# Attention weighs V in column halves of the array, with separate ones matmuls for the softmax sums

### What does this kernel compute?

```python
u = rms_norm(h, norm_mix[l])
q, k, v, xl, gl = jnp.split(jnp.einsum('bsd,de->bse', u, w_in[l]), splits, axis=-1)
q = apply_axial_rope(rms_norm(q, q_norm[l]), cos, sin)      # 8 heads of 64
k = apply_axial_rope(rms_norm(k, k_norm[l]), cos, sin)      # 2 heads of 64
s = jnp.einsum('bkgqd,bksd->bkgqs', qblk, kt) * scale       # no mask, 2048 keys
p = jax.nn.softmax(s, axis=-1)
attn_out = jnp.einsum('bkgqs,bksd->bkgqd', p, vt)
# group B: conv, gates and scans over xl, gl -> lru_out
mixed = concat([rms_norm(attn_out, ...), rms_norm(lru_out, ...)])
h = h + jnp.einsum('bse,ed->bsd', mixed, w_out[l])
u = rms_norm(h, norm_ffn[l])
ff = silu(u @ w_gate) * (u @ w_up)
h = h + ff @ w_down
```

### Which lines change?

V is kept as 128 columns for each key chunk (both heads side by side) instead of two copies of 64 columns and a column of ones. Two steps are weighed at a time. Head 0 is multiplied with V's columns 0 to 63 and lands in partitions 0 to 63 of bank 4, head 1 with columns 64 to 127 and lands in partitions 64 to 127 of it. Four matmuls with a 32-column block of ones put the sums of the two heads and two steps into the four 32-partition strips of bank 5; VectorE adds the even and the odd steps' sums later. VectorE's copy of head 1's V (ev1) is gone; the copy of a finished block out of PSUM becomes two copies of 128x512. The scheduler has other ranks, delays, pace and spare banks, and so gives another order.

```diff
-    "pv": ("PE", 0.45),
+    "pv": ("PE", 0.8),
...
-EARLY = 54
+EARLY = 48
-SWITCH = 1.3
+SWITCH = 0.897
-RELEASE_EARLY = 2.945
-PACE = 8.622
+RELEASE_EARLY = 2.378
+PACE = 5.757
-PACE_FROM = 122
+PACE_FROM = 125
-CAST_AT = 150.0
+CAST_AT = 172.5
-WORTH = 0.3
+WORTH = 0.35
-SPARE = {'pj': 1, 'xss': 1, 'gate': 0}
+SPARE = {'pj': 2, 'xss': 1, 'gate': 0}
-FEAR = 0.803
+FEAR = 0.923
...
             add("exp", s, si)
-            add("pv", s, si)
+            if si % 2:
+                add("pv", s, si)
...
-                    mm(bank(4)[0:65, :], lhsT=V0[s][:, kc, :], rhs=Pb[i % NPB][:, 0:512], start=kc == 0, stop=kc == 15)
-                    mm(bank(5)[0:65, :], lhsT=V1[s][:, kc, :], rhs=Pb[i % NPB][:, 512:1024], start=kc == 0,
-                       stop=kc == 15).then_inc(weighed, 1)
+                    for e in range(2):
+                        for u in range(2):
+                            mm(bank(4)[64 * u:64 * u + 64, :], lhsT=V[s][:, kc - 1 + e, 64 * u:64 * u + 64],
+                               rhs=Pb[(i - 1 + e) % NPB][:, 512 * u:512 * u + 512], start=kc - 1 + e == 0, stop=kc - 1 + e == 15)
+                    for e in range(2):
+                        for u in range(2):
+                            part = 64 * e + 32 * u
+                            ins = mm(bank(5)[part:part + 32, :], lhsT=ones_bf[:, 0:32],
+                                     rhs=Pb[(i - 1 + e) % NPB][:, 512 * u:512 * u + 512], start=kc == 1, stop=kc == 15)
+                    ins.then_inc(weighed, 2)
...
-                    q.wait_ge(weighed, i - NPB + 1)
+                    q.wait_ge(weighed, ((i - NPB) | 1) + 1)
...
-                    q.at(engine.tensor_copy(out=osb[n % 2][0:65, :], in_=bank(4, 1024)[0:65, :])).then_inc(o_out, 1)
+                    q.at(engine.tensor_copy(out=osb[n % 2], in_=bank(4))).then_inc(o_out, 1)
+                    engine.tensor_copy(out=osm[n % 2], in_=bank(5)).then_inc(o_out, 1)
...
-                    q.at(engine.reciprocal(out=smb[m % 2], in_=smb[m % 2])).then_inc(sum_inv, 1)
+                    t = smb[m % 2]
+                    q.at(tt(out=t[:, 0, :], in0=t[:, 0, :], in1=t[:, 1, :], op=ALU.add)).then_inc(sum_all, 1)
+                    q.wait_ge(sum_all, m + 1)
+                    q.at(engine.reciprocal(out=t[:, 0, :], in_=t[:, 0, :])).then_inc(sum_inv, 1)
```

More of the change, by code:

```diff
@@ L96 @@
     "xss": ("PE", 0.22), "pj": ("PE", 1.75), "qy": ("PE", 0.22), "qz": ("PE", 0.45), "score": ("PE", 0.36),
-    "pv": ("PE", 0.45), "gate": ("PE", 0.22), "mss": ("PE", 0.22), "hss": ("PE", 0.22), "out": ("PE", 1.75),
+    "pv": ("PE", 0.8), "gate": ("PE", 0.22), "mss": ("PE", 0.22), "hss": ("PE", 0.22), "out": ("PE", 1.75),
     "gu": ("PE", 1.75), "dn": ("PE", 2.4),
@@ L101 @@
     "hsq": ("ACT", 0.59), "gt": ("ACT", 0.6),
-    "u": ("DVE", 0.72), "ev1": ("DVE", 0.4), "qm": ("DVE", 1.42), "rot": ("DVE", 0.72), "o": ("DVE", 1.25),
+    "u": ("DVE", 0.72), "qm": ("DVE", 1.42), "rot": ("DVE", 0.72), "o": ("DVE", 1.25),
     "sums": ("DVE", 0.3), "tap": ("DVE", 1.6), "gx": ("DVE", 1.6), "rx": ("DVE", 1.3), "scan": ("DVE", 2.45),
@@ L111 @@
 }
-RANK = {'xss': 0, 'pj': 6.5, 'qy': 0, 'qz': 0, 'score': 1, 'pv': 3, 'gate': 2, 'mss': 0, 'hss': 0, 'out': 4, 'gu': 6, 'dn': 5, 'xsq': 3, 'xr': 1, 'ev': 1, 'qr': 0, 'exp': 2, 'tanh': 2, 'decay': 2, 'root': 2, 'mr': 2, 'hr': 0, 'hsq': 3, 'gt': 1, 'u': 1.5, 'ev1': 4, 'qm': 0, 'rot': 0, 'o': 0, 'sums': 0, 'tap': 3, 'gx': 3, 'rx': 3, 'scan': 1, 'lro': 5, 'att': 3, 'msq': 2, 'mnm': 0, 'ra': 1, 'hadd': 1, 'u2': 1, 'gs': 0, 'ff': 0, 'hd': 0, 'st': 0, 'tap0': 1, 'cast': 1, 'square': 1, 'both': 1, 'wcast': 2, 'hs': 0, 'x': 2, 'rope': 0, 'q': 0, 'os': 0, 'rs': 0, 'cl': 0, 'zg': 0, 'lrs': 0, 'rec': 0, 'res': 0, 'attl': 0}
+RANK = {'xss': 0, 'pj': 6.5, 'qy': 0, 'qz': 0, 'score': 2, 'pv': 3, 'gate': 2, 'mss': 2, 'hss': 0, 'out': 5, 'gu': 6, 'dn': 5, 'xsq': 3, 'xr': 1, 'ev': 1, 'qr': 0, 'exp': 2, 'tanh': 2, 'decay': 2, 'root': 1, 'mr': 4.5, 'hr': 0, 'hsq': 3, 'gt': 1, 'u': 1.5, 'qm': 0, 'rot': 0, 'o': 0, 'sums': 0, 'tap': 3, 'gx': 3, 'rx': 3, 'scan': 1, 'lro': 5.5, 'att': 3, 'msq': 2, 'mnm': 0, 'ra': 0, 'hadd': 1, 'u2': 0.5, 'gs': 0, 'ff': 0, 'hd': 0, 'st': 0, 'tap0': 1, 'cast': 3, 'square': 1, 'both': 0, 'wcast': 0, 'hs': 0, 'x': 0, 'rope': 0, 'q': 0, 'os': 0, 'rs': 1, 'cl': 0, 'zg': 0.5, 'lrs': 0, 'rec': 1, 'res': 0, 'attl': 0}
 KB = {"x": 512, "rope": 512, "q": 128, "os": 256, "rs": 16, "cl": 512, "zg": 512, "lrs": 256, "rec": 512, "res": 2048,
@@ L154, in all_items @@
             add("ev", g, pos)
-            if pos == 1:
-                add("ev1", g, 1)
             if pos in QK:
@@ L252, in after @@
         return [("u", g, 7)]
-    if kind in ("ev", "qy", "qr", "qm", "qz", "rot", "st", "ev1") and item[2] in QK:
+    if kind in ("ev", "qy", "qr", "qm", "qz", "rot", "st") and item[2] in QK:
         pos = item[2]
@@ L271, in after @@
         return [("pj",) + item[1:]] + ([("st", (m - 4) // 8, (m - 4) % 8 + 6)] if item[2] > 5 else [])
-    if kind == "ev1":
-        return [("ev", g, 1)]
     if kind == "st":
@@ L287, in after @@
         i = NSTEP * g + item[2]
-        return [score_of(i)] + ([("pv",) + divmod(i - NPB, NSTEP)] if i >= NPB else [])
+        return [score_of(i)] + ([("pv",) + divmod((i - NPB) | 1, NSTEP)] if i >= NPB else [])
     if kind == "pv":
@@ L291, in after @@
         n = 16 * s + si // 16
-        free = [("o",) + divmod(n - 1, 16)] if si % 16 == 0 and n else []
+        free = [("o",) + divmod(n - 1, 16)] if si % 16 == 1 and n else []
         c = 4 * s + si % 16 // 4
-        return [("exp", s, si), ("ev", c, 1), ("ev1", c, 1)] + free
+        return [("exp", s, si), ("ev", c, 1)] + free
     if kind == "o":
@@ L562, in freed_by @@
     if kind == "pj":
-        return ("qm" if item[2] in QK else "ev1" if item[2] == 1 else "ev",) + item[1:]
+        return ("qm" if item[2] in QK else "ev",) + item[1:]
     if kind == "gate":
@@ L587, in frees @@
         return [item]
-    return [item] if kind == "ev1" or kind == "ev" and item[2] > 5 else []
+    return [item] if kind == "ev" and item[2] not in QK else []
 def place(plan):
@@ L702, in build @@
     gl_d = [scratch("gl_d%d" % s, [4, 128, S], F32) for s in range(NSEQ)]
-    at_d = [scratch("at_d%d" % s, [4, 4, 2, 64, 512], F32) for s in range(NSEQ)]
-    sm_d = [scratch("sm_d%d" % s, [4, 4, 1024], F32) for s in range(NSEQ)]
+    at_d = [scratch("at_d%d" % s, [4, 4, 128, 512], F32) for s in range(NSEQ)]
+    sm_d = [scratch("sm_d%d" % s, [4, 2, 4, 1024], F32) for s in range(NSEQ)]
     rs_d = [scratch("rs_d%d" % s, [4, 4, 1024], F32) for s in range(NSEQ)]
@@ L710, in build @@
     with ExitStack() as st:
-        ARENA = 212768
+        ARENA = 212832
         arena = st.enter_context(nc.sbuf_tensor("arena", [128, ARENA // 2], BF16))
@@ L724, in build @@
         ones_bf, blk_bf = cm_bf[:, 0, :], cm_bf[:, 1, :]
-        RKV = Region(arena, RC0.ptr, RC0.ptr + 16576)
-        kT, V0, V1 = [], [], []
+        RKV = Region(arena, RC0.ptr, RC0.ptr + 16384)
+        kT, V = [], []
         for _ in range(2):
             kT.append(RKV.alloc([128, S], BF16))
-            V0.append(RKV.alloc([128, 16, 65], BF16))
-            V1.append(RKV.alloc([128, 16, 65], BF16))
-        RB = Region(arena, RKV.end, RKV.end + 18688)
+            V.append(RKV.alloc([128, 16, 128], BF16))
+        RB = Region(arena, RKV.end, RKV.end + 18944)
         Pb = [RB.alloc([128, 1024], BF16) for _ in range(NPB)]
         qb = [RB.alloc([128, 512], BF16) for _ in range(2)]
-        osb = [RB.alloc([128, 1024], F32) for _ in range(2)]
-        smb = [RB.alloc([128, 32], F32) for _ in range(2)]
+        osb = [RB.alloc([128, 512], F32) for _ in range(2)]
+        osm = [RB.alloc([128, 512], F32) for _ in range(2)]
+        smb = [RB.alloc([128, 2, 32], F32) for _ in range(2)]
         RCC = Region(arena, RB.end, RB.end + 71776)
@@ L822, in build @@
         wo_cast, wg_cast, wu_cast, wd_cast = (landings(n + "_cast", m) for n, m in (("wo", 1), ("wg", 6), ("wu", 6), ("wd", 4)))
-        consts_v, consts_a, ones_set, halo_set = signal("consts_v"), signal("consts_a"), signal("ones_set"), signal("halo_set")
+        consts_v, consts_a, halo_set = signal("consts_v"), signal("consts_a"), signal("halo_set")
         x_sq, x_ss, x_rs, x_u = signal("x_sq"), signal("x_ss"), signal("x_rs"), signal("x_u")
-        proj, v0_out, v1_out, staged = signal("proj"), signal("v0_out"), signal("v1_out"), signal("staged")
+        proj, v_out, staged = signal("proj"), signal("v_out"), signal("staged")
         q_sq, q_ss, q_rs, q_nm, q_pm, q_rt = (signal("q_" + n) for n in ("sq", "ss", "rs", "nm", "pm", "rt"))
-        scored, exped, weighed, o_out, sum_inv = (signal(n) for n in ("scored", "exped", "weighed", "o_out", "sum_inv"))
+        scored, exped, weighed, o_out, sum_all, sum_inv = (signal(n) for n in ("scored", "exped", "weighed", "o_out", "sum_all", "sum_inv"))
         tap0, taps, xc_bf = signal("tap0"), signal("taps"), signal("xc_bf")
@@ L853, in released @@
```

(55 more changed lines are left out.)

### What did one profiled run look like?

How to read it: one execution, slowest core, us unless ns; L and a number is a source line. 1 busy time by engine, 2 the same in 40 slices (tenths; PEclk the granted TensorE clock), 3 DMA queues, 4 the chain that set the end, 5 groups by cost and what they waited for, 6 DMA issues and landing times.

```text
span 1978.4 us, 24149 instructions; the slowest of 8 cores (1944.1 to 1978.4 us)
## 1 busy us (share of the span) xinstructions
PE 1771.2 (90%) x8208; PEld 723.0 (37%) x8208; DVE 962.8 (49%) x1209; ACT 1089.0 (55%) x1362; POOL 264.6 (13%) x295
## 2 busy tenths in 40 slices
PE   4888857767589989998999999999999999999997
PEld 2433322222133333333434333343344444444443
DVE  2355747645254654545725465444426545544241
ACT  3657968787675795577656777766612112121010
POOL 2223524423000111011100121200000000000000
PEclk8988978888899999999999999999999999999999
DMA  9548787687625436544546335545377686665622
GB/s 179 177 147 180 144 174 152 147 146 165 193 80 145 131 94 194 172 133 116 150 148 195 110 110 175 164 127 155 112 224 226 177 272 186 192 196 160 186 75 79
DMA packets 145044, 311.00 MB, mean 157 GB/s; under 512 B 19168, under 2 KB 27616, under 8 KB 144256
## 3 DMA queue, kind: packets, MB, share of 16 engines
q1 hardware_dynamic: 129488, 247.96, 43.9%
q0 software_dynamic: 15440, 61.49, 13.7%
HBM read 282.51 MB, written 69.99 MB: 178 GB/s over the span
## 4 chain that ended last, share of the span: by engine, by line
PE 69%; ACT 10%; issue 8%; DMA 7%; DVE 5%; SPq 1%; POOL 0%; ACTq 0%; POOLq 0%; DVEq 0%
PE ps_all L1044 28%; PE ps_all L1054 13%; PE ps_all L971 7%; PE ps_all L1036 5%; PE ps_all L999 5%; PE ps_all L1014 4%; PE ps_all L1015 3%; ACT arena L1113 3%; DMA lr_d<-arena 2%; DMA arena<-rs_d 2%; ACT arena L1124 2%; ACT arena L1066 1%; DMA arena<-rope 1%; PE ps_all L966 1%; DMA rs_d<-arena 1%
## 5 line engine op out<-in xcount | busy, mean ns | idle before, releaser
L1044 PE MATMUL ps_all<-arena 128*128 128x512 bf16 x2816 | 638.0, 381 | 17.4 <-DVE arena L1325 9.5
L1113 ACT ACTIVATE arena<-ps_all 128x1024 bf16<-128x1024 f32 x512 | 501.9, 1024 | 214.8 <-PE ps_all L999 152.6
L1044 PEld LDWEIGHTS ps_all<-arena 128*128 128x128 bf16 x2816 | 270.3, 98 | 363.6 <-issue 50.2
L1163 ACT ACTIVATE arena<-ps_all 128x512 f32<-128x512 f32 x176 | 105.4, 599 | 399.8 <-PE ps_all L1044 398.7
L1054 PE MATMUL ps_all<-arena 128*128 128x512 bf16 x1408 | 315.4, 380 | 0.0
L1325 DVE SCALAR_TENSOR_TENSOR arena<-arena,ps_all 128x512 f32<-128x512 f32 x176 | 120.6, 685 | 252.2 <-ACT arena L1163 252.1
L971 PE MATMUL ps_all<-arena 128*128 128x512 bf16 x832 | 209.1, 402 | 17.4 <-DVE arena L1192 8.0
L1014 PE MATMUL ps_all<-arena 128*65 128x512 bf16 x512 | 203.6, 398 | 16.1 <-ACT arena L1113 13.2
L1015 PE MATMUL ps_all<-arena 128*65 128x512 bf16 x512 | 199.6, 390 | 0.0
L1054 PEld LDWEIGHTS ps_all<-arena 128*128 128x128 bf16 x1408 | 137.0, 98 | 168.7 <-issue 6.7
L999 PE MATMUL ps_all<-arena 64*128 64x512 bf16 x1024 | 164.6, 390 | 34.8 <-ACT arena L1113 34.0
(11 more groups left out here) (76 smaller groups left out, 1510.1 us busy)
## 6 DMA issues: line engine op xcount, KB each, us to landing
arena<-wd_s SPq DMA_DIRECT2D x128, 352.0 KB, 3.5
arena<-wg_s SPq DMA_DIRECT2D x176, 256.0 KB, 2.7
arena<-wu_s SPq DMA_DIRECT2D x176, 256.0 KB, 2.7
arena<-xT SPq DMA_DIRECT2D x64, 512.0 KB, 8.3
arena<-wo_s SPq DMA_DIRECT2D x64, 256.0 KB, 3.5
outT<-arena POOLq DMA_DIRECT2D x64, 256.0 KB, 3.3
xl_d<-arena POOLq DMA_DIRECT2D x32, 256.0 KB, 4.6
gl_d<-arena POOLq DMA_DIRECT2D x32, 256.0 KB, 8.1
```

Source lines behind the costliest of these rows:

```text
L1044: ins = mm(out, lhsT=wr[w_slot[n]][:, k, :], rhs=u2T[:, k, :], start=k == 0, stop=k == 7)
L1113: q.at(act(out=Pb[i % NPB], in_=bank(pair(i)[0], 1024), func=AF.Exp, scale=0.125)).then_inc(exped, 1)
L1163: q.at(act(out=tg[f % (RING_LATE[2] if late else RING_EARLY[2])], in_=bank(bank_of[("gu", g, item[2], 0)]), func=AF.Tanh, scale=0.5)).then ...
```

### How long did it take before?

| | |
|---|---|
| median of 3 runs | 1972.11 us (1971.61 to 1980.84) |
| profiled execution | 1979.9 us; span of its slowest core 1978.4 us |
| spans of the 8 cores | 1944.1 to 1978.4 us |
| TensorE matmul busy | 1771.2 us (90%), 8208 matmuls |
| VectorE busy | 962.8 us (49%) |
| ScalarE busy | 1089.0 us (55%) |
| DMA | 311.00 MB, 157 GB/s on average |
| chain that ended last | TensorE 69%, ScalarE 10%, DMA 7%, VectorE 5% of the span |

### What happened to the run time?

The edit cost 1.5% of the run time.

The kernel after takes 2005.89 us (median of 4 runs, 1997.41 to 2011.24) where before takes 1976.47 in the runs beside it: a ratio of 1.0153, 95% interval 1.0097 to 1.0209. The ratio leaves out one of the four runs of before (2077.31 us), which fell into a slower state that some executions of any of these kernels show. The kernel after is slower; 1946 us had been forecast.

A forecast was written before the change was run, and what follows sets the result against it. TensorE was taken to bound the kernel from about 600 us on; about 23 us saved over 196 pairs there, some 3 us earlier and zero for the new order gave 1946 us, between 1922 and 1971.

The forecast's parts named there:

- the size of the saving: Weighing of two steps: three slots cost 0.65 to 0.81 us against 0.86, saving 0.05 to 0.215 us a pair.
- the tiles run side by side: Weighing of two steps: eight matmuls need three slots, two pairs of column halves and one group of four strips.
- the feared 2140 us: Weighing: column tiles not side by side, 0.86 us more a pair, 168 us in all; slower by over 0.5% given 0.12.
- The 0.27: Upper price in us of a weighing slot, from two pairs of row-half score matmuls taking 0.54 us.
- The count of 196 pairs behind 600 us: Attention behind 600 us: 393 steps, about 196 pairs, each giving the saving, most likely about 23 us together.
- The added VectorE copy of each block and the sums' transfers: Finished blocks: VectorE has room for the extra copy, and the added sums' small transfers are off the path.
- the order as zero: New scheduler order, smaller pace, attention ahead of feed-forward work: counted as zero, give or take 10 us.
- TensorE's slots behind 600 us: From about 600 us on TensorE sets the time, so a slot saved there comes off the end.
- the prediction had put half: Before 600 us: a saved TensorE slot is worth perhaps half; the early pairs add some 3 us.

### Why was the prediction wrong?

The prediction took TensorE's slots as the bound behind 600 us, let the new form save 0.05 to 0.215 us per pair of steps (23 us behind 600 us, 3 ahead of it), counted the new order as zero give or take 10 us, and gave 1946 us. Measured was 1.0153 of the kernel before (1.0097 to 1.0209), about 30 us more instead of 26 less.

**The main cause: two halves of about 15 us each.** The new form costs 0.8% instead of saving time: with the old matmuls in the new order the kernel took 1.0076 of before (1.0042 to 1.0110), and with the new ones 1.0153; under the old scheduler numbers the same swap of form took it from 1.0213 to 1.0296. The new order costs the other 0.8%, by the same run with the old matmuls in it.

**The step that failed first: the size of the saving.** That the tiles run side by side was right, and the feared 2140 us did not come: eight matmuls take three slots. But the three slots were put at 0.65 to 0.81 us, at most 0.27 a slot, and the weighing measured 0.89, where four full matmuls had taken 0.86. The 0.27 had been read from score matmuls in row halves, two slots with one change of tile shape behind them: about 0.23 us and then 0.31. It was a slot with half a change in it. The pair before makes two changes of shape (full to row halves, row halves to full); the pair after makes four (full, row halves, column halves, strips, full). Counted in TensorE's timelines there are 564 changes before and 1069 after, means of the 8 cores. A kernel that puts the ones matmuls between the two pairs of halves, with nothing but one more change per pair, took 1.01 us for a weighing instead of 0.89 and 18 us more in all (1.0245 against 1.0153). So two more changes, at about 0.12 us each, eat the one slot of 0.215 us that the form saves.

The Trainium skill, page "TensorEngine Tiling (Array Packing)", section "Key Properties", says that changing the tiling mode drains TensorE. The price of 0.09 to 0.12 us per change at full clock fits that; a drain itself cannot be seen in these traces.

The count of 196 pairs behind 600 us also held loads of ScalarE's activation table; there are 194, which changes nothing.

**Where the form's own 15 us lie.** The medians of the weighing say zero, 0.88 us against 0.89 in the same order, where score matmuls come before and full ones after. Where full matmuls stand on both sides, about one pair in seven, the new form needs 0.97 us and the old 0.86, with the change in front counted. Over all pairs this is some 0.015 us each, 4 us. The other 11 us are no matter of slots. TensorE's time from its first matmul to its last can be split into waits before a matmul (idle for more than 0.15 us), the extra of matmuls at the lower clock (half of the busy time at a granted clock of 0.5, an estimate: in the trace of before a matmul of 512 columns takes 0.43 us there and 0.215 at the higher level), and the rest, which is what the same work takes at the higher level:

| us, mean of 8 cores, one execution each | waits | lower clock | rest |
|---|---|---|---|
| before | 165.8 | 54.7 | 1719.2 |
| after | 176.6 | 77.7 | 1712.9 |
| old matmuls in the new order | 179.5 | 61.5 | 1713.6 |
| old matmuls in pairs, old numbers | 201.4 | 65.8 | 1712.6 |
| new matmuls in pairs, old numbers | 203.6 | 82.2 | 1712.1 |
| after, most ones matmuls left out | 195.8 | 96.4 | 1636.1 |

Each time the form is swapped in, waits and rest stay within 3 us of what they were and the lower clock takes 16 us more. Executions of one kernel lie up to 14 us apart, so it is the agreement of the two swaps that carries this. The mean granted clock says the same (means of the 8 cores 0.956 to 0.948, and 0.952 to 0.943). By place, the form costs 1.6 us by the first down projection: the slower matmuls ahead of it mostly take the place of waits for ScalarE's exps. It costs 11 more up to group 4's, of which waits are 3.6 us, the lower clock 4.8 and the rest 2.6; under the old numbers that stage loses 13.8 (4.6, 6.6 and 2.5). Why the clock falls with the new form was not tested. The added VectorE copy of each block and the sums' transfers are not what costs: TensorE's waits that a block copy ended are 4.8 us after and 7.3 with the old matmuls in the new order, and the output projection, which stands behind the sums' transfers, waits some 2 us after and 1.5 with the old matmuls, means of the 8 cores.

**The second step that failed: the order as zero.** It costs about 15 us (8 to 22), just beyond the margin of 10. The new order ends the input projections 18 us earlier (451.1 against 469.1 us), but begins the output projection 11.5 us later (558.0 against 546.5), with 68 attention steps between the two instead of 51. There attention has little beside it, and ScalarE sets the pace: a pair of steps takes 2.52 us where its own matmuls need about 1.4, and each pair of scores waits 0.8 to 1.0 us for the exps. The 17 more steps at this pace are 21 of the 30 us by which the stretch grew. In the table, the old matmuls in the new order have 14 us more waits than before, 7 us more at the lower clock and 6 us less rest: the order's price is mostly waits. The clock falls in that stretch too (460 to 480 and 480 to 500 us: 0.91 and 0.83 before, 0.59 and 0.83 with the old matmuls in the new order, 0.61 and 0.73 after, in the slowest cores). Between the last input projection and the first output projection TensorE stands at the lower level for 17 of 77 us before, 30 of 107 in the new order and 56 of 107 with the new form in it, means of the 8 cores; so the larger part of the added time at the lower level came with the form.

**What was right.** TensorE's slots behind 600 us do reach the end: leaving out seven of eight ones groups took 34 us off (0.9978 against 1.0153). But not every slot: in the means of the 8 cores 77 us of the rest went, and waits and lower clock gave 19 each back. Behind the first down projection 35 of 45 us arrived; ahead of it 3 of some 31, where the prediction had put half.

**What stays open.** What in the new form brings the clock down. Weighing in pairs alone (old matmuls, old numbers) took 1.0213, the new numbers alone 1.0130, both 1.0076. They lean on each other, and which part of the 0.8% belongs to which has no meaning by itself. An order fitted to the old matmuls in pairs was not tried, nor one with fewer changes of shape.

### What carries over to other kernels?

Count changes of tile shape as well as slots when a matmul is split into column or row tiles: here a change cost 0.09 to 0.12 us and a full slot 0.215, so a form that saves one slot and adds two changes saves nothing; keep matmuls of one shape together. Where two forms cost the same in slots, compare their time at the lower clock: here it differed by 16 us. Take a slot's price from neighbours of the same shape, not from a short group whose end includes the change. And a slot saved in a stretch where TensorE waits for another engine is mostly lost: here 3 of 31 us came through.

### What did the runs show of the hardware that was not expected?

Less TensorE work can make an attention step slower. With the ones matmuls left out, TensorE did 55.94 us of 80 us at a granted clock of 0.50 (1.2 GHz); the scores of a pair took 1.04 us instead of 0.61, and a pair 2.73 us, where the kernel with more matmuls needed 2.52 at the higher level. The scores lie in the chain with the exps, so the lower clock lengthens the pair although TensorE has time to spare. Over the whole way from the last input projection to the first output projection it came out even: 107 us in both kernels, with some 12 us less TensorE work in one of them.
